# Hybrid decoder trunk on eight cores: attention masks in the idle half of the scores' rows, and the normalised input transposed by DMA

### What does this kernel compute?

```python
def hybrid_layer(x, w_in, w_out, g_pre, g_post, lb, g_head, sinks):
    h = rms_norm(x, g_pre)
    proj = jnp.einsum('bsd,de->bse', h, w_in)            # 1024 -> 6400
    q_h, f_h, i_h, z_h, q_a, k_a, v_a, z_a = jnp.split(proj, SPLIT_POINTS, axis=-1)
    o_h = hgrn2(q_h, f_h, i_h, lb)                       # 8 heads, 128x128 state
    o_h = rms_norm(o_h, g_head).reshape(B, S, HG_WIDTH) * jax.nn.silu(z_h)
    q_a, k_a = rotary(q_a), rotary(k_a)                  # 16 query heads, 2 key heads of 64
    o_a = sliding_window_attention(q_a, k_a, v_a, sinks) * jax.nn.silu(z_a)
    y = jnp.einsum('bse,ed->bsd', jnp.concatenate([o_h, o_a], axis=-1), w_out)
    return x + rms_norm(y, g_post)

# attention: a block of 128 queries sees its own block of keys and the one before
diff = qpos - kpos
mask = (diff >= 0) & (diff < 128) & key_exists
s = jnp.where(mask, s * ATT_SCALE, -1e30)
```

### Which lines change?

The two mask matmuls go away. Each key tile gets a fixed half: for 64 queries at a time, 64 rows of contraction carry the keys' dimensions, and the other 64 carry a table of 0 and 1 (`c_hide`: is this key hidden from query r). The queries' other half holds -30000 times an identity (`c_neg`), so that one matmul yields score plus mask. A unit of 128 queries is done in two matmuls with 256 columns each (64 queries of four heads), each with its own key tile. So the query tile doubles (`qa` 128x2048, `qaT` 16 blocks), the keys are transposed once (`kS`, 128x128) and copied four times by two further DMAs into `kTm`; the fixed halves are written once at the start. `X(g)` becomes a DMA transpose from `xk` straight to `xT2`, issued by SP ahead of the load of `xt`, and VectorE multiplies `xT2` in place. The rotation of the keys uses `tR` in place of `tRk`, with new waits. The diff, cut to its core:

```diff
+        qa = sb("qa", [128, 2, 8, 128], BF16)
+        qaT = sb("qaT", [128, 16, 128], BF16)
+        ka = sb("ka", [128, 128], BF16)
+        kS = sb("kS", [128, 128], BF16)
+        kTm = sb("kTm", [128, 2, 3, 2, 128], BF16)
-        n_const0, n_const = 2, 7
+        n_const0, n_const = 2, 9
 # SyncE
+                def X(g):
+                    sp.wait_ge(s_xn, g + 1)
+                    after(sp, s_PZ, 4 * (g - 1))
+                    sp.dma_start_transpose(out=xT2[g % 2][:], in_=xk[:]).then_inc(s_X, 16)
+                X(0)
                 load_cs(0)
                 load_cs(1)
                 load_x(1)
+                for i in range(2):
+                    other = slice(64 - 64 * i, 128 - 64 * i)
+                    sp.dma_start(out=qa[:, i, :, other], in_=c_neg.rearrange("p (a r) -> p a r", a=8)).then_inc(s_const, 16)
+                    sp.dma_start(out=kTm[other, i].rearrange("p b h t -> p (b h t)"), in_=c_hide).then_inc(s_const, 16)
                     if n is not None:
+                        if n + 1 < G:
+                            X(n + 1)
                         if n + 2 < G:
                             load_x(n + 2)
                             load_cs(n + 2)
                         sp.wait_ge(s_q2, 3 * (n + 1))
                         after(sp, s_scc, 4 * n)
-                        sp.dma_start_transpose(out=qaT[:], in_=qa[:]).then_inc(s_qaT, 16)
-                        sp.dma_start_transpose(out=kT[n % 2][:], in_=ka[:, 0:256]).then_inc(s_kT, 16)
+                        sp.dma_start_transpose(out=qaT[:], in_=qa[:].rearrange("p g j r -> p (g j r)")).then_inc(s_qaT, 16)
+                        after(sp, s_kT, 32 * n)
+                        sp.dma_start_transpose(out=kS[:], in_=ka[:]).then_inc(s_kS, 16)
                     if c is not None:
                         sp.wait_ge(s_Oh, 2 * (c + 1))
                         after(sp, s_Y, 2 * c)
                         sp.dma_start_transpose(out=OT[:, 0:8, :], in_=O_bf[:, 0:1024]).then_inc(s_OT[0], 16)
+                    if n is not None:
+                        sp.wait_ge(s_kS, 16 * (n + 1))
+                        for i in range(2):
+                            own = slice(64 * i, 64 * i + 64)
+                            sp.dma_start(out=kTm[own, i, n % 2:n % 2 + 2].rearrange("p b h t -> p (b h) t"),
+                                         in_=kS[own].unsqueeze(1).broadcast_to([64, 4, 128])).then_inc(s_kT, 16)
 # TensorE
-                def X(g):
-                    pe.wait_ge(s_xn, g + 1)
-                    for c in range(8):
-                        ins = pe.transpose(out=pcb[:, c * 128:(c + 1) * 128], in_=xk[:, c * 128:(c + 1) * 128], identity=ident[:])
-                    ins.then_inc(s_X, 1)
+                def att_scores(u, block):
+                    gg, jh = divmod(u, 2)
+                    for h in range(2):
+                        qs = slice(h * 64, (h + 1) * 64)
+                        ins = pe.matmul(pb[:].rearrange("p (a t) -> p a t", a=4)[:, :, qs], lhsT=kTm[:, gg, block, h, :],
+                                        rhs=qaT[:, 8 * gg + 4 * jh:8 * gg + 4 * jh + 4, qs], start=True, stop=True)
+                    return ins
                 def att_prev(g, u):
-                        pe.matmul(pb[:], lhsT=ident[:], rhs=mprev[:], start=True, stop=False)
-                        pe.matmul(pb[:], lhsT=kT[1 - g % 2][:, gg, :], rhs=qaT[:, 4 * jh:4 * jh + 4, :],
-                                  start=False, stop=True).then_inc(s_scp, 1)
+                        att_scores(u, 2 - 2 * (g % 2)).then_inc(s_scp, 1)
                 def att_cur(g, u):
-                    pe.matmul(pb[:], lhsT=ident[:], rhs=mcur[:], start=True, stop=False)
-                    pe.matmul(pb[:], lhsT=kT[g % 2][:, gg, :], rhs=qaT[:, 4 * jh:4 * jh + 4, :],
-                              start=False, stop=True).then_inc(s_scc, 1)
+                    att_scores(u, 1).then_inc(s_scc, 1)
                     if c is not None:
                         pe.wait_ge(s_qaT, 16 * (c + 1))
-                        pe.wait_ge(s_kT, 16 * (c + 1))
+                        pe.wait_ge(s_kT, 32 * (c + 1))
                         proj(n, V_, P0, s_PV)
-                        if n + 1 < G:
-                            if c is not None:
-                                pe.wait_ge(s_Ab, 2 * c + 2)
-                                after(pe, s_Sa, 2 * with_next(c))
-                            X(n + 1)
 # VectorE
-                def copy_xT(g):
-                    dve.wait_ge(s_X, g + 1)
-                    after(dve, s_PZ, 4 * (g - 1))
-                    dve.tensor_tensor(out=xT2[g % 2][:], in0=pcb.rearrange("p (c t) -> p c t", c=8),
-                                      in1=gpre[:, g // NT, :].unsqueeze(2).broadcast_to([128, 8, 128]), op=ALU.mult).then_inc(s_xT, 1)
+                def weigh_xT(g):
+                    xT = xT2[g % 2]
+                    dve.wait_ge(s_X, 16 * (g + 1))
+                    dve.tensor_tensor(out=xT[:], in0=xT[:], in1=gpre[:, g // NT, :].unsqueeze(2).broadcast_to([128, 8, 128]), op=ALU.mult).then_inc(s_xT, 1)
-                    k_free = 3 * g + (-1, 1, 0)[k]
+                    k_free = 3 * g + k
 # POOL
-                    after(pool, s_qaT if k < 2 else s_kT, 16 * g)
+                    after(pool, s_qaT if k < 2 else s_kS, 16 * g)
```

More of the change, by code:

```diff
@@ L73, in build_program @@
     c_tribf = dt_in("c_tribf", [128, 128], BF16)
-    c_mprev = dt_in("c_mprev", [128, 512], BF16)
-    c_mcur = dt_in("c_mcur", [128, 512], BF16)
+    c_neg = dt_in("c_neg", [128, 512], BF16)
+    c_hide = dt_in("c_hide", [64, 768], BF16)
     c_m0 = dt_in("c_m0", [128, 512], BF16)
@@ L114, in build_program @@
         gate_a = sb("gate_a", [128, D], BF16)
-        qa = sb("qa", [128, D], BF16)
-        qaT = sb("qaT", [128, 8, 128], BF16)
-        ka = sb("ka", [128, 384], BF16)
-        kT = [sb("kT%d" % i, [128, 2, 128], BF16) for i in range(2)]
+        qa = sb("qa", [128, 2, 8, 128], BF16)
[3 more added lines that the diff above has]
+        kTm = sb("kTm", [128, 2, 3, 2, 128], BF16)
         Vaug = [sb("Vaug%d" % i, [128, 2, 65], BF16) for i in range(3)]
@@ L207, in build_program @@
         s_qaT = sem("qaT")
+        s_kS = sem("kS")
         s_kT = sem("kT")
@@ L289, in _ @@
                     sp.dma_start(out=t_[:], in_=c_).then_inc(s_const0, 16)
-                for t_, c_ in ((m0, c_m0), (lbt, lb_t), (tribf, c_tribf), (mprev, c_mprev), (mcur, c_mcur)):
+                for t_, c_ in ((m0, c_m0), (lbt, lb_t), (tribf, c_tribf)):
                     sp.dma_start(out=t_[:], in_=c_).then_inc(s_const, 16)
@@ L315, in _ @@
                         after(sp, s_scc, 4 * n)
-                        sp.dma_start_transpose(out=qaT[:], in_=qa[:]).then_inc(s_qaT, 16)
-                        sp.dma_start_transpose(out=kT[n % 2][:], in_=ka[:, 0:256]).then_inc(s_kT, 16)
+                        if n == 0:
+                            sp.wait_ge(s_const, 16 * n_const)
+                        sp.dma_start_transpose(out=qaT[:], in_=qa[:].rearrange("p g j r -> p (g j r)")).then_inc(s_qaT, 16)
+                        after(sp, s_kT, 32 * n)
+                        sp.dma_start_transpose(out=kS[:], in_=ka[:]).then_inc(s_kS, 16)
                     if c is not None:
@@ L566, in square_x @@
                     after(act, s_K, 2 * with_next(g - 2))
-                    after(act, s_X, g)
+                    after(act, s_X, 16 * g)
                     act.activation(out=xk[:], in_=xt[:], func=AF.Square, accum_out=ssx[:]).then_inc(s_sqx, 1)
@@ L822, in part @@
                     def part(i):
-                        return (tR[:, i * 256:i * 256 + w] if k < 2 else tRk[:, i, :]).rearrange("p (a c) -> p a c", a=nh)
-                    k_free = 3 * g + (-1, 1, 0)[k]
+                        return tR[:, i * 256:i * 256 + w].rearrange("p (a c) -> p a c", a=nh)
+                    k_free = 3 * g + k
                     if k < 2:
@@ L873, in _ @@
                 dve.wait_ge(s_const0, 16 * n_const0)
-                copy_xT(0)
+                weigh_xT(0)
                 dve.wait_ge(s_const, 16 * n_const)
@@ L932, in _ @@
                     if n is not None and n + 1 < G:
-                        copy_xT(n + 1)
+                        weigh_xT(n + 1)
                     if d is not None:
@@ L1032, in _ @@
                 FIRST_RECAST = 4
-                qav = qa[:].rearrange("p (j g t c) -> p j g t c", j=8, g=2, t=2)
-                kav = ka[:].rearrange("p (a r) -> p a r", a=2)[:, :, 0:64].rearrange("p a (t c) -> p a t c", t=2)
+                qav = [qa[:, i, :, 64 * i:64 * i + 64].rearrange("p j (t c) -> p j t c", t=2) for i in range(2)]
+                kav = ka[:].rearrange("p (a t c) -> p a t c", a=2, t=2)
                 for n, c, d in steps():
                     if n is not None:
-                        rotate(n, 0, qav[:, :, 0], 8)
+                        rotate(n, 0, qav[0], 8)
                     if n == 0:
@@ L1040, in _ @@
```

(8 more changed lines are left out.)

10 lines of the change are left out of this document (1 added, 9 removed).

### Where does the old version spend its time?

How to read it: one execution, slowest core, us unless ns; L and a number is a source line. 1 busy time by engine, 2 the same in 40 slices (tenths; PEclk the granted TensorE clock), 3 DMA queues, 4 the chain that set the end, 5 groups by cost and what they waited for, 6 DMA issues and landing times.

```text
span 2463.7 us, 68315 instructions; the slowest of 8 cores (2459.9 to 2463.7 us)
## 1 busy us (share of the span) xinstructions
PE 2339.3 (95%) x20832; PEld 1420.0 (58%) x20832; DVE 1785.4 (72%) x4664; ACT 1326.3 (54%) x2279; POOL 1375.6 (56%) x1498
## 2 busy tenths in 40 slices
PE   3599999999999999999999999999999999999996
PEld 2256556656655665655655655665665566565563
DVE  1177777777777778777778777777777877877873
ACT  1155555556556555555555555555555655555552
POOL 2255565566556556556546556556555655655653
PEclk8799999999999999999999999999999999999998
DMA  9952655755655642333585243233233233233222
GB/s 152 160 86 67 119 96 88 124 98 92 118 100 95 117 90 60 76 90 64 148 223 146 67 90 74 62 90 80 57 86 90 60 76 90 63 73 90 62 65 66
DMA packets 360835, 231.01 MB, mean 94 GB/s; under 512 B 298400, under 2 KB 333728, under 8 KB 358688
## 3 DMA queue, kind: packets, MB, share of 16 engines
q1 hardware_dynamic: 325152, 192.05, 33.1%
q0 software_dynamic: 35328, 34.61, 11.5%
HBM read 157.38 MB, written 50.86 MB: 85 GB/s over the span
## 4 chain that ended last, share of the span: by engine, by line
PE 63%; DVE 14%; issue 11%; ACT 6%; DMA 3%; DVEq 1%; POOL 0%; ACTq 0%; POOLq 0%; SPq 0%
PE P L372 29%; PE P L363 13%; PE P L451 10%; DVE lf L751 4%; DMA Win<-w_in 3%; PE pb L418 2%; DVE tR L837 2%; DVE S L796 1%; DVE tR L838 1%; PE pms L441 1%; PE pb L428 1%; PE pb L419 1%; PE pb L429 1%; PE pc L378 1%; ACT tQ L588 1%
## 5 line engine op out<-in xcount | busy, mean ns | idle before, releaser
L372 PE MATMUL P<-Win,xT 128*128 128x512 bf16 (+1 forms) x4608 | 1017.1, 371 | 31.3 <-DMA Win<-w_in 31.1
L372 PEld LDWEIGHTS P<-Win,xT 128*128 128x128 bf16 x4608 | 428.9, 98 | 462.3 <-issue 50.0
L363 PE MATMUL P<-xT,Win 128*128 128x128 bf16 x8192 | 496.9, 221 | 29.2 <-DMA Win<-w_in 23.9
L363 PEld LDWEIGHTS P<-xT,Win 128*128 128x128 bf16 x8192 | 478.0, 99 | 59.3 <-issue 30.4
L451 PE MATMUL P<-Wout,OT 128*128 128x512 bf16 x2048 | 485.6, 381 | 3.9 <-DMA OT<-O_bf 3.9
L995 POOL TENSOR_TENSOR qa<-tR 128x256 bf16<-128x256 f32 x128 | 94.0, 735 | 526.3 <-DVE tR L835 526.2
L451 PEld LDWEIGHTS P<-Wout,OT 128*128 128x128 bf16 x2048 | 192.1, 98 | 218.4 <-issue 8.3
L854 DVE SCALAR_TENSOR_TENSOR O_bf<-pms,rden,gate_a 128x64 bf16<-128x64 f32 x1024 | 220.0, 276 | 64.4 <-DVE rden L848 64.2
L621 ACT ACTIVATE PTc<-pb 128x512 bf16<-128x512 f32 x256 | 152.5, 596 | 207.7 <-PE pb L429 200.9
L1013 POOL TENSOR_TENSOR xr<-xr,tY 128x1024 f32<-128x1024 f32 x64 | 150.5, 2352 | 177.3 <-DVE tY L861 177.3
L616 ACT ACTIVATE PTp<-pb 128x512 bf16<-128x512 f32 x240 | 142.4, 593 | 184.0 <-PE pb L419 184.0
(11 more groups left out here) (95 smaller groups left out, 3898.1 us busy)
## 6 DMA issues: line engine op xcount, KB each, us to landing
xt<-x SPq DMA_DIRECT2D x64, 512.0 KB, 4.1
xr<-x SPq DMA_DIRECT2D x64, 512.0 KB, 3.7
x<-xr SPq DMA_DIRECT2D x32, 512.0 KB, 4.1
out<-xr SPq DMA_DIRECT2D x32, 512.0 KB, 3.0
Win<-w_in POOLq DMA_DIRECT2D x12, 1024.0 KB, 22.6
w_in<-w_in POOLq DMA_DIRECT2D x12, 1024.0 KB, 15.0
Win<-w_in SPq DMA_DIRECT2D x12, 1024.0 KB, 10.6
Wout<-w_out POOLq DMA_DIRECT2D x2, 2048.0 KB, 18.8
```

What stands on the lines that cost most here:

```text
L363: ins = pe.matmul(bank[:, hh * 128:(hh + 1) * 128], lhsT=Wg[j][:, c, hh * 128:(hh + 1) * 128], rhs=xT[:, c, :], start=(c == 0), stop=(c == 7))
L372: ins = pe.matmul(bank[:, 0:w], lhsT=xT[:, c, :], rhs=Wg[j][:, c, :], start=(c == 0), stop=(c == 7))
```

### What were the times without the change?

| | |
|---|---|
| median of 3 runs | 2468.66 us (2468.3 to 2841.55) |
| profiled execution, its own time | 2465.25 us |
| span of its slowest core | 2463.7 us (cores: 2459.9 to 2463.7) |
| mean granted TensorE clock | 0.980 to 0.987 on the cores |
| busy: PE | 2339.3 us, 95% |
| busy: DVE | 1785.4 us, 72% |
| busy: POOL | 1375.6 us, 56% |
| busy: ACT | 1326.3 us, 54% |

### What did the forecast say?

VectorE and TensorE were taken as level in the step's first part, TensorE as bound in the second. Gains of 55.5 us, less 7, 2 and 1.5, were put at 48 with the last tiles: 2420.5 us, range 2404 to 2450.

### Faster or slower?

Faster: a run takes 1.4% less time than it did.

The changed kernel takes 2434.43 us, median of four runs (2429.2 to 2438.34), beside 2468.48 us for the kernel before. The ratio is 0.9861, 95% interval 0.9834 to 0.9888: 34 us less, 1.4%, within 2% of before. The forecast was 48 us less; the time lies in its range, 14 us above its value. The profiled execution took 2438.34 us, the span of its slowest core, core 7, is 2436.8 us.

What follows compares the result with a forecast made beforehand.

Steps and rivals of the forecast that it cites:

- The two parts of the step: Up to the second `att_values`, 14.76 us, VectorE and TensorE are level, so savings give nothing; afterwards TensorE's savings pay.
- rival 1: All of TensorE's saving comes back as time, 2.21 us a step, 137 us in 62 steps: 2332 us; chance 0.05.
- The price of the split product: In the scores, two matmuls of 256 columns cost the same 0.22 us as one of 512.
- rival 2: The split score matmuls cost double, 0.4 us back in the step's second part, 25 us: 2446 us; chance 0.07.
- What a step gains: After the second `att_values`: 0.44 us from unit 3's two masks plus 0.45 from the transpose, 0.89 us in 58 steps.
- X's cover and `weigh_xT`: X by DMA lands 0.1 us before VectorE's multiply, about 1.2 us long; ZA has 1.2 us of cover.
- rival 5: X lands over 4.6 us after issue and VectorE holds TensorE: 2470 us at 5.4, 2520 at 6.2; chance 0.05.
- Rival 3: VectorE's second scan collides more often with POOL, 0.78 us a step, 48 us: 2469 us, no change; chance 0.06.
- Rival 4: New TensorE waits in each step drop its clock to 1.2 GHz, costing 50 us net: 2470 us; chance 0.05.
- Hidden, with 5 us of cover.: SP's later transfers all land by 1835, `kTm` first needed near 1840, so their delay costs TensorE nothing.
- I put their delay at 7 us.: At the start, added constants, first X and doubled `qaT` in the saturated DMA queue cost 7 us, bounds 0 and 17.7.
- X(32) stands behind weight loads: 2 us.: Where the layers change, the DMA transpose X queues behind weight loads and costs 2 us, once.

Runs made afterwards that it cites:

- e1: The changed kernel with the transpose X put back on TensorE, so the masks' part of the change alone: 2441.26 us, ratio 0.9908.
- e2: The kernel before with only the transpose X moved to DMA and VectorE multiplying in place, masks as before: 2439.82 us, ratio 0.9887.
- e5: The changed kernel with VectorE's `rope(n, 1)` cut to two of its eight heads: 2377.27 us, ratio 0.964.
- e6: The kernel before with VectorE's `rope(n, 1)` cut to two of its eight heads: 2449.6 us, ratio 0.993.
- e4: The changed kernel with SP issuing the `kkT` transpose ahead of the two copies to `kTm`: 2428.72 us, ratio 0.9839.
- e12: The changed kernel with new constants on their own semaphore, `kkT` transpose ahead of the `kTm` copies, recast at the head of POOL's step: 2429.71 us, ratio 0.9838.
- e11: e12 with VectorE's `state_add(c, 1)`, `keys(n, 0)` later, `norm_y` ahead of `weigh_xT`, ScalarE's `exp_cur(c, 1)` earlier; second scan unmoved: 2385.2 us, ratio 0.965.
- e7: The changed kernel with VectorE's `out_att(c, 0)` ahead of the second scan, `keys(n, 0)` later, `norm_y` earlier, ScalarE's `exp_cur(c, 1)` earlier: 2527.38 us, ratio 1.0248.

### Why was the prediction right or wrong?

**Right, and shown.** *The two parts of the step.* VectorE holds the first part: 14.76 us before, after, in e1 and in e2; with less work for VectorE it fell by 1 us (e5), and by 0.2 where TensorE still had its masks (e6). So six of eight masks paid nothing, and rival 1 (2332 us) is out. *The price of the split product*, 0.22 us, which shuts out rival 2. *What a step gains*: 0.89 us were foretold, 0.95 measured, 0.50 of it by the masks (0.44 foretold) and 0.45 by the transpose. *X's cover and `weigh_xT`*: no idle time ahead of it, 1.21 us, so rival 5 did not come in the steady step; in step 30 it did, with X 7.2 us after its issue where 4.6 were the bound. *Rival 3*: the scans' mean is 1346 ns after and 1367 before, so VectorE and POOL collide no more often than they did. *Rival 4*: granted clock 1.00 in all three parts of the step, so it did not come there; but behind the longer waits that I had not foreseen it did, as said below. The first part's waits were put at 1.6 us and listed at 0.91; by the starts of the matmuls they are 1.8, and this changes nothing in the time.

**Wrong, by the terms of the sum.**

*"Hidden, with 5 us of cover."* This is the step that failed. It took the doubled `qaT` at an issue time like that of the single one, put `kkT` "near 1829.5" and asked only when each transfer is needed in a step without other traffic. Measured: the issue takes 3.35 us (median) in place of 1.24, up to 4.22 in the long step. The row reaches `kkT` some six microseconds later relative to POOL's recast (5.3 ahead of it before, 1.05 behind it after), which I had not looked at at all, though it goes out in 17 steps of the first layer. The sum had 1.5 us for all late landings; they cost 16.9 us on the slowest core, 13.0 of waits and 3.9 of the lower clock behind them, and 3.2 us on core 1. e1 and e2 show that it takes both halves of the change: the masks' half brings `kkT` 3.7 us closer to the recast, X 1.2, and neither alone makes TensorE wait. e4 shows that with `kkT` out first the waits for it are gone, and e12 the same lateness on `kTm`, which then goes out behind the recast. The prediction's cover was read in the second layer, where there is no recast.

*"I put their delay at 7 us."* Measured 10.9 on the slowest core and 10 as the mean, within its bounds of 0 and 17.7; the variants with the same start lie at 7 to 8, so the size was near and the profiled execution a dear one. X alone brings 1.1 and the masks' part 5.3. The mechanism was in part another than named: besides 3.8 us ahead of the first scores, a wait of 2.75 us for `kkT`, and VectorE's rotation behind POOL, which stands 21.85 us at an issue instead of 15.92. The stand alone does not give the cost: in e2 it is 19.7 to 21.7 us on the eight cores, and the start only 1.1 us longer.

*"X(32) stands behind weight loads: 2 us."* 4.7 on the slowest core, 0 to 7 over the cores: rival 5 and rival 4 in one step, 2.73 us of wait and then the lower clock. With X alone (e2) no core has this delay and no landing of X beyond the first steps takes more than 5.1 us, so the weight loads by themselves don't explain it; what does stays open.

Put together: the steps without the long ones gave 60.8 us where 55.5 were foretold, and the three terms took 16.9 + 10.9 + 4.7 = 32.5 where 7 + 2 + 1.5 = 10.5 were. The tail took 1.4 more, and the span fell by 26.9. By the medians of the runs it is 34 us, since the profiled execution was the longest of four.

**Open.** Why a small transfer behind the recast needs up to 15 us, and not merely its share of the engines, no run here takes apart; only the order was varied, and no run took the recast away or moved it within the step. How the start's 7 to 10 us divide among the new constants and the doubled `qaT` was not tried either. Which core is hit by the long steps changes from run to run.

### What carries over to other kernels?

Split a step at the points where engines hand over and ask in each part which engine's row ends it: a saving on an engine that is level with another is worth what the second allows, and in e11 the order of the second engine's row, with one `exp` of ScalarE moved, was then worth more than the saving (44 us beside 34). Before moving an instruction there, follow what is released by it on a third engine and what stands behind *that*, as e7 did not. A DMA that gets larger costs issue time too, and pushes every transfer of its row back, perhaps behind a bulk transfer that is issued by another engine at its own time; look for those in every stage of the kernel, not only in the one where the step was read. A wait that comes of it can cost more than its length, as the clock's fall behind it did here.

### What did the runs show of the hardware?

- The issue of a DMA transpose on SP takes 1.24 us for 128x1024 bf16 and a median of 3.35 us for 128x2048, with a minimum of 2.12.
- An eight-block transpose issued 1.05 us behind a bulk cast of POOL was there 15 us later; 32 that went out up to 1.6 us behind one landed after 10.5 us in the median. Issued 0.8 us or more ahead of the cast, and ahead of two small copies, none of 128 needed more than 5.9 us (e4).
- POOL stood 22 us at a DMA's issue while the DMA share was 1.13, with its arithmetic queued behind.
- A matmul whose output was written in pieces of 64 columns into PSUM cost no more per column than a contiguous one: 0.22 us for two of 256.
- TensorE's granted clock was 0.50 from 531.94 to 538.70 us, around the end of a wait of 5.57 us, and 0.72 on average over the 6 us that hold a wait of 2.66 us; in a step with waits of 0.67 and 0.17 us it stayed at 1.00.
